# The x blocks of a hybrid decoder layer: which buffer each one shares, and at which step its parts are done

**Profile.** One profiled execution on the slowest core, in us unless ns is written; L12 is line 12 of the kernel. 1 busy time (PEld: TensorE's weight loads), 2 busy tenths in 40 slices (PEclk: granted clock), 3 DMA queues, 4 the chain that ended last, 5 costly groups with the idle time before them and its releaser, 6 DMA issues.

```text
span 380.0 us, 7472 instructions; the slowest of 8 cores (376.5 to 380.0 us)
## 1 busy us (share of the span) xinstructions
PE 360.8 (95%) x3024; PEld 347.5 (91%) x3024; DVE 191.1 (50%) x546; ACT 107.9 (28%) x214; POOL 1.8 (0%) x11
## 2 busy tenths in 40 slices
PE   0999998896999999999999999999999999999997
PEld 0999997895999999999989698999999999999997
DVE  1228879857899997879771230533222222210000
ACT  2323386535454234331168131213000000000000
POOL 0000000000000000000000000000000000000000
PEclk9999999998999999999999999999999999999999
DMA  7999998857797046030099965689999999999950
GB/s 181 312 338 342 325 324 293 277 188 213 227 194 231 3 121 235 1 121 1 2 258 327 307 236 167 204 270 280 295 294 288 303 277 295 290 270 277 310 163 14
DMA packets 24265, 86.00 MB, mean 226 GB/s; under 512 B 2948, under 2 KB 5124, under 8 KB 23832
## 3 DMA queue, kind: packets, MB, share of 16 engines
q1 hardware_dynamic: 23944, 84.87, 72.1%
q10 hardware_dynamic: 288, 0.66, 0.8%
HBM read 83.92 MB, written 7.08 MB: 239 GB/s over the span
## 4 chain that ended last, share of the span: by engine, by line
PE 78%; DMA 6%; DVE 6%; ACT 4%; SPq 3%; DVEq 2%; issue 1%; ACTq 0%
PE ps L526 46%; DMA raw<-weights 6%; PE ps L479 4%; PE ps L481 4%; PE ps L480 4%; PE ps L498 4%; PE ps L496 4%; PE ps L497 4%; PE ps L456 2%; SPq L358 1%; DVE conv L953 1%; PE ps L554 1%; PE ps L574 1%; DVE wlo L887 1%; ACT whi L702 1%
## 5 line engine op out<-in xcount | busy, mean ns | idle before, releaser
L526 PE MATMUL ps<-nx,raw 128*128 128x132 f32 x704 | 79.5, 276 | 0.0
L526 PEld LDWEIGHTS ps<-nx,raw 128*128 128x128 f32 x704 | 79.4, 190 | 0.0
L953 DVE SCALAR_TENSOR_TENSOR conv<-ubuf,vec,conv 128x128 f32<-128x128 f32 x240 | 71.1, 347 | 5.3 <-issue 1.0
L526 PE MATMUL ps<-xw,raw 128*128 128x162 f32 x256 | 38.7, 314 | 9.5 <-DMA raw<-weights 9.5
L526 PEld LDWEIGHTS ps<-xw,raw 128*128 128x128 f32 x256 | 38.0, 200 | 9.7 <-DMA raw<-weights 8.8
L526 PE MATMUL ps<-xn,raw 128*128 128x132 f32 x352 | 43.2, 281 | 1.0 <-DVE qT L938 1.0
L526 PEld LDWEIGHTS ps<-xn,raw 128*128 128x128 f32 x352 | 42.0, 194 | 2.3 <-DVE qT L938 1.4
L526 PE MATMUL ps<-ax,raw 128*128 128x132 f32 x352 | 39.8, 276 | 0.0
L526 PEld LDWEIGHTS ps<-ax,raw 128*128 128x128 f32 x352 | 39.7, 190 | 0.0
L479 PE MATMUL ps<-whi,xhi 128*128 128x256 f32 (+1 forms) x120 | 34.7, 289 | 0.0
L481 PE MATMUL ps<-whi,xlo 128*128 128x256 f32 (+1 forms) x120 | 33.6, 280 | 0.0
(11 more groups left out here) (174 smaller groups left out, 446.6 us busy)
## 6 DMA issues: line engine op xcount, KB each, us to landing
raw<-weights SPq DMA_DIRECT2D x127, 512.0 KB, 5.9
kvs<-cache SPq DMA_DIRECT2D x7, 584.0 KB, 7.7
xs<-x SPq DMA_DIRECT2D x4, 896.0 KB, 10.0
raw<-weights SPq DMA_DIRECT2D x8, 384.0 KB, 4.8
kcT<-kcT SPq DMA_DIRECT2D x1, 1152.0 KB, 11.3
vc<-vc SPq DMA_DIRECT2D x1, 1152.0 KB, 14.4
kvs<-cache SPq DMA_DIRECT2D x1, 1016.0 KB, 12.8
xg<-xg ACTq DMA_DIRECT2D x2, 324.0 KB, 6.7
```

The lines of the kernel that those rows point to most:

```text
L526: mm = T.matmul(bank(u), raw[n % NRAW][:, o:o + P], x[:, k, :], start=k == 0, stop=k == nk - 1)
L953: V.scalar_tensor_tensor(dst, src, w, dst, ALU.mult, ALU.add)
```

**Starting point.**

| what | before |
|---|---|
| time, 3 runs | 382.84, 414.51, 434.07 us; median 414.51 |
| profiled execution | 381.79 us, span 380.0 us; cores 376.5 to 380.0 us |
| granted TensorE clock, mean by core | 0.995 to 0.996 |
| busy share of the span | PE 95%, DVE (VectorE) 50%, ACT (ScalarE) 28% |
| one tap on VectorE (L953), 128x128 | 347 ns mean, x240 |
| load of one x block | 896 KB, 10.0 us from issue to landing (median of 4) |

**Computes.**

```python
xn = rms_norm(x, norm_w)                       # T = 1024 prompt tokens, 4 sample tokens per core
q, k, v, ua, ub, ga, gb = split(xn @ w_in)     # 3 groups of 4 heads, widths 64; D = C = 1024
q, k = rms_norm(q, q_norm_w), rms_norm(k, k_norm_w)
u = ua * sigmoid(ub)
c = causal depthwise conv(u, width 31)         # 31 "taps" per channel tile
A = dilated window attention(q, k, v; (128,1), (512,4), (2048,16)) @ w_att
B = silu(layer_norm(c)) @ w_conv_out
x = x + (sigmoid(ga) * A + sigmoid(gb) * B) @ w_out
x = x + (silu(g) * up) @ w_down                # g, up = rms_norm(x) @ w_gate_up
```

**Change tried.** Blocks 1 and 3 now share the first staging buffer, 2 and 4 the second (before: 2 and 3 the first, 1 and 4 the second), and the loads stand at other places of SyncE's queue with the waits that this needs. The tables of steps are new: which step splits which weight chunk, squares, folds, averages and scales which block. The fold of a block is done in two parts, in two steps. The number of taps per step is new (248 in all, as before). The split of the tokens before the own ones (xb) and the copies of q into qblk come one and two steps later.

```diff
@@ -126,23 +126,24 @@
 
 
 
-SPLIT_AT = {U_Q + 2: [0], U_Q + 3: [1], U_K0: [2], U_K0 + 1: [3], U_GB: [4], U_GB + 1: [5], U_GB + 7: [6], U_K1 + 2: [7],
+SPLIT_AT = {U_Q + 2: [0], U_Q + 3: [1], U_Q + 5: [2], U_K0 + 1: [3], U_GB + 3: [4], U_GB + 4: [5], U_K1: [6], U_K1 + 2: [7],
             U_V1 + 3: [8], U_K2: [9], U_K2 + 1: [10], U_K2 + 3: [11]}
-X_SQUARE = {6: 1, U_Q + 1: 2, U_V0 + 2: 3, U_GB + 2: 4}
-X_FOLD = {7: 1, U_Q + 2: 2, U_GB: 3, U_GB + 3: 4}
-X_MEAN = {9: 1, U_Q + 4: 2, U_GB + 2: 3, U_GB + 5: 4}
-X_RSQRT = {10: 1, U_Q + 5: 2, U_GB + 3: 3, U_GB + 7: 4}
-X_NORM = {9: (0, 0), 10: (0, 1), 12: (1, 0), 13: (1, 1), U_Q + 5: (2, 0), U_K0: (2, 1), U_GB + 4: (3, 0), U_GB + 5: (3, 1),
-          U_K1: (4, 0), U_K1 + 1: (4, 1)}
-X_HI = {11: 0, 14: 1, U_K0 + 1: 2, U_GB + 6: 3, U_K1 + 2: 4}
-X_LO = {11: 0, 15: 1, U_K0 + 1: 2, U_GB + 6: 3, U_K1 + 2: 4}
+X_SQUARE = {6: 1, U_K0: 2, U_V0 + 2: 3, U_K1 + 3: 4}
+
+X_FOLD = {7: (1, 0), 8: (1, 1), U_K0: (2, 0), U_K0 + 1: (2, 1), U_GB: (3, 0), U_GB + 1: (3, 1), U_V1: (4, 0), U_V1 + 1: (4, 1)}
+X_MEAN = {10: 1, U_K0 + 1: 2, U_GB + 3: 3, U_V1 + 1: 4}
+X_RSQRT = {11: 1, U_V0: 2, U_GB + 4: 3, U_V1 + 2: 4}
+X_NORM = {9: (0, 0), 10: (0, 1), 13: (1, 0), 14: (1, 1), U_V0: (2, 0), U_V0 + 1: (2, 1), U_GB + 5: (3, 0), U_GB + 6: (3, 1),
+          U_V1 + 3: (4, 0), U_V1 + 4: (4, 1)}
+X_HI = {11: 0, U_Q: 1, U_V0 + 2: 2, U_GB + 7: 3, U_V1 + 5: 4}
+X_LO = {11: 0, U_Q: 1, U_V0 + 2: 2, U_GB + 7: 3, U_V1 + 5: 4}
 
 TAP_ORDER = [(k, tau) for half in range(2) for tau in range(CW) for k in range(4 * half, 4 * half + 4)]
 
 
 def taps_in(s):
 
-    for to, n in ((KT, 0), (12, 4), (U_Q, 2), (U_K0, 1), (U_V0, 4), (U_GB, 5), (U_K1, 1), (U_V1, 7), (U_K2, 8)):
+    for to, n in ((KT, 0), (12, 2), (U_Q, 1), (U_K0, 2), (U_V0, 4), (U_GB, 3), (U_K1, 3), (U_V1, 10), (U_K2, 6), (U_V2, 10)):
         if s < to:
             return n
     return 8
@@ -227,7 +228,7 @@
     xs0 = at("xs0", [P, KT, XW], F32, kv0)
     (xs1, xoh, xol), end_x = region(kv2, ("xs1", [P, KT, XW], F32), ("xoh", [P, KT, P], F32R), ("xol", [P, KT, P], F32R))
     assert kv0 + size([P, KT, XW]) <= kv2 and end_x <= end_kv
-    xst = (None, xs1, xs0, xs0, xs1)
+    xst = (None, xs0, xs1, xs0, xs1)
 
     def vblock(n):
         return vb0[:, n, :] if n < VB0[1] else vb1[:, n - VB0[1], :] if n < VB0[2] else vb2[:, n - VB0[2], :]
@@ -340,15 +341,15 @@
     @block.sync
     def _(sp):
         def load_x(i):
-            if i == 2:
+            if i == 1:
 
                 sp.wait_ge(s_xw, KT)
                 sp.wait_ge(s_xsq, 1)
             if i == 3:
-                sp.wait_ge(s_xlo, 3)
-            if i == 4:
                 sp.wait_ge(s_xlo, 2)
                 sp.wait_ge(s_xb, 1)
+            if i == 4:
+                sp.wait_ge(s_xlo, 3)
             sp.dma_start(xst[i][:, :, :], a[f"x{i}"]).then_inc(s_xst[i], 16)
 
         def load_chunk(n):
@@ -378,15 +379,15 @@
                     sp.dma_start(t[:, :], a[name]).then_inc(s_qkw, 16)
             if n == 6:
                 sp.dma_start(xres[:, :, :], a["x0"]).then_inc(s_res, 16)
-            if n == 5:
+            if n == 8:
                 load_x(1)
-            if n == 12:
+            if n == 16:
                 load_x(2)
             if n == GB0 + 3:
+                load_x(3)
+                sp.dma_start(mask[:, :], a["mask"]).then_inc(s_mask, 16)
+            if n == GB0 + 7:
                 load_x(4)
-                sp.dma_start(mask[:, :], a["mask"]).then_inc(s_mask, 16)
-            if n == KV0[0] + 11:
-                load_x(3)
             if n == KV0[1] + 3:
                 sp.wait_ge(s_ut, 1)
                 sp.dma_start(a["utail"], ut[:, :, :, :]).then_inc(s_out, 16)
@@ -709,7 +710,7 @@
 
         def x_square(i):
             act.wait_ge(s_xst[i], 16)
-            act.wait_ge(s_xmean, i)
+            act.wait_ge(s_xmean, 1)
             A.activation(xsq[:, :, :, slice(*XM[i])], xst[i][:, :, :].rearrange("p k (r m) -> p k r m", r=NR), ACT.Square).then_inc(s_xsq, 1)
 
         def x_rsqrt(i):
@@ -814,7 +815,7 @@
                     act.preload_act_table_set("silu_and_others")
             if s in X_HI:
                 x_hi(X_HI[s])
-            if s == U_Q + 1:
+            if s == U_Q + 2:
                 xb_hi()
             for i in SPLIT_AT.get(s, []):
                 split_hi(i)
@@ -886,14 +887,16 @@
             dve.wait_ge(s_hi, i + 1)
             V.tensor_tensor(wlo[n % NRAW][:, :], raw[n % NRAW][:, :], whi[i % NW][:, :].bitcast(F32), ALU.subtract).then_inc(s_lo, 1)
 
-        def x_fold(i):
+        def x_fold(i, part):
             m = slice(*XM[i])
-            dve.wait_ge(s_xsq, i + 1)
-            for n in (4, 2, 1):
-                last = V.tensor_tensor(xsq[:, 0:n, :, m], xsq[:, 0:n, :, m], xsq[:, n:2 * n, :, m], ALU.add)
-                if n > 1:
-                    dve.drain()
-            last.then_inc(s_xfold, 1)
+            if part == 0:
+                dve.wait_ge(s_xsq, i + 1)
+                V.tensor_tensor(xsq[:, 0:4, :, m], xsq[:, 0:4, :, m], xsq[:, 4:8, :, m], ALU.add)
+            else:
+                dve.drain()
+                V.tensor_tensor(xsq[:, 0:2, :, m], xsq[:, 0:2, :, m], xsq[:, 2:4, :, m], ALU.add)
+                dve.drain()
+                V.tensor_tensor(xsq[:, 0:1, :, m], xsq[:, 0:1, :, m], xsq[:, 1:2, :, m], ALU.add).then_inc(s_xfold, 1)
 
         def x_norm(i, half):
             if i:
@@ -1071,17 +1074,17 @@
             for i in SPLIT_AT.get(s, []):
                 split_lo(i)
             if s in X_FOLD:
-                x_fold(X_FOLD[s])
+                x_fold(*X_FOLD[s])
             if s in X_NORM:
                 x_norm(*X_NORM[s])
             if s in X_LO:
                 x_lo(X_LO[s])
-            if s == U_Q + 2:
+            if s == U_Q + 3:
                 xb_lo()
             for _i in range(n - n // 2):
                 tap(taps_done)
                 taps_done += 1
-            if s == U_GB:
+            if s == U_GB + 2:
                 dve.wait_ge(s_qblk0, 1)
                 dve.drain()
                 for hh in range(2):
```

**Estimate beforehand.** The prediction took TensorE, busy for 95% of the span, as the bound. Its terms, 5 + 1.2 - 2 - 1 = 3.2 us off 382.8 us, gave 379.6 us, with a range of 374.5 to 384.5 us.

**After the run.** Run time went up by 2.9%.

| what | before | after |
|---|---|---|
| times compared | 381.81, 382.84 us | 393.39 to 394.52 us (4 runs, median 394.3) |
| ratio to before, 95% interval | | 1.0293 [1.026, 1.0327] |
| profiled execution: span, cores | 380.0 us, 376.5 to 380.0 | 392.7 us, 385.2 to 392.7 |
| granted TensorE clock by core | 0.995 to 0.996 | 0.978 to 0.991 |

The kernel became slower by 2.9%. In some executions some cores show a mean granted clock of 0.92, whatever the kernel; the times and spans compared here leave those runs or cores out.

What follows compares the result with a forecast made beforehand.

Steps and rivals of the forecast that it cites:

- Splitting the fifth key/value chunk later: Before block 3's mean: split behind the fold returns gaps of 3.3 and 0.4 us and most of the clock's 1.7 us, about 5 us.
- The change acts on the gaps before that: TensorE is nearly full from about 100 us; idle gaps and lower clock between 60 and 100 us total 7.9 us.
- Block 4's subtraction lands just at the start of K2: At the start of K2: a new wait, charged 0.5 us.
- the mean of block 2: TensorE's mean now comes right behind block 2's fold: a new wait, charged 0.5 us.
- Sixteen more taps in gb: About 5 us more VectorE work before block 3's scalings and subtraction; K1's second unit waits, charged 2 us.
- some 2 us: With the added gb taps and block 4's fold gone from that stretch, VectorE ends this much later.
- the forecast's way to the slower side: VectorE, tap-packed in gb and K1, delays block 3 and 4 subtractions 4 to 5 us each; clock drops; 390.5 us; slower 0.05.
- Block 2's steps leave the q units: In q: half of the 1.5 us gap goes, perhaps half of the next; together 1.2 us gained.
- most of 1.7 us: Last stretch of 60 to 100 us: granted clock of 0.83 costs 1.7 us, mostly regained within the about 5 us.

**Why the prediction was wrong.**

Forecast were 379.6 us and a range of 374.5 to 384.5 us; measured were 394.3 us, 2.9% slower. The main cause: the new places of loads and steps made three waits of TensorE, on the slowest core of 5.7 us in GLU and q (2.4 + 3.3), 5.7 us before K1's second unit and 4.1 us at the mean of block 4 and the start of K2 (1.2 + 2.9), each followed there by a lower clock. With only these places mended (block 4's load two chunks later, block 4's steps two earlier, block 1's steps later), the mean span of the cores at a clock above 0.96 fell from 389.1 to 379.6 us, against 379.0 us for the kernel before. Alone, on another chip, the three took 1.012, 1.013 and 1.019 times the kernel before. Each shortened the stage where it acts by 3 to 5 us against the other two; these gains overlap, so they don't divide the 10 us.

- **Splitting the fifth key/value chunk later, with block 3's load "ahead of that chunk's", was to give "about 5 us" back.** The step that failed first. The gap at the mean of block 3 did go. But the load of block 4 now stood right ahead of the same chunk, and it waited 13.3 us for xlo of block 2, which the change had itself moved from 73.4 to 85.7 us. The chunk was split at 96.4 us instead of 85.9 us, and VectorE came to xlo of block 3 at 108.1 instead of 101.0 us. With block 4's load alone moved two chunks back, the wait before K1's second unit was 1.0 to 2.5 us by core, where 1.7 to 5.3 us were with that load left in place on the same chip. And block 3's load had stood right ahead of the chunk before the change too, and had not been what held it: in that trace it was issued at 75.5 us, while the chunk waited until 81.3 us for its ring buffer, which V0's matmuls were still reading. The Trainium skill ("DMA: Bandwidth & Descriptors", section "Queues, rings and completion order") says that each DMA engine consumes the descriptors of a ring in order; the trace agrees so far that block 4's 896 KB landed 6.8 us after their issue and the chunk, issued 0.4 us behind them, 8.2 us after its own, where 4.5 us had been enough.
- **"The change acts on the gaps before that", counted between 60 and 100 us alone.** The second failure. It also moved block 1's load three chunks back, to reuse a buffer, while its square stayed at step 6. ScalarE waited 6.7 us there; TensorE waited 5.7 us behind it, and q came 3.6 us late. The forecast had no term for the first 60 us. With block 1's steps alone later, the first square of q came 3.0 us earlier than in the kernels with one of the other repairs on that chip (mean of eight cores). With all three repairs 1.1 us of the wait at q stay.
- **"Block 4's subtraction lands just at the start of K2", charged with 0.5 us, as was the mean of block 2.** The mean of block 2 waited 0.8 us; for block 4 it was the right place and the wrong size. Block 4's square moved from gb to the end of K1, its xlo began at 144.6 instead of 114.6 us, and TensorE waited 1.2 us at the mean and 2.9 us before K2. With block 4's steps alone two earlier, the wait before K2 was gone.
- **Sixteen more taps in gb were to cost 2 us at "the second unit of K1".** A wait there was foreseen. Block 4's fold, which leaves that stretch, took 2.3 us on VectorE, so 5 us of taps less that fold is nearer 3 us than the "some 2 us" of the forecast; with the three repairs 3.2 us stay. But the tap layout was not the cause of the loss: with the old taps alone the kernel took 1.032 times the time before, and both waits stayed at 4.1 us on the slowest core. That the remaining 3.2 us are the taps' is not shown, as fewer taps on top of the repairs were not run. So the forecast's way to the slower side, VectorE packed with taps at 390.5 us, named the places of two waits and not their reason.
- **"Block 2's steps leave the q units", a gain of 1.2 us.** Hidden in the changed kernel by the wait in front of q, and the same move delayed xlo of block 2, for which block 4's load waited. With the three repairs the last q unit is squared at 60.7 us against 63.1 us before, while the first comes at 51.9 against 51.3 us (means of eight cores): a gain is there, of 2.4 us by the end of q.
- **The clock.** The forecast took back most of 1.7 us; instead three more waits were followed by a lower clock. After the wait of 5.7 us the matmuls over 328 columns took 0.47 us each, where those over 320 columns had taken 0.31 us, and the granted clock of 110 to 112 us was 0.50, the lower level of 1.2 GHz; from 114 us on it was 1.00, the full 2.4 GHz. The Trainium skill ("TensorE: Matmul & The Clock Gate", section "Part 1: The HAM clock gate") describes a gate that halves the clock of an idle array and releases it with activity; these rows agree. Not every wait had this price: on one core of the changed kernel 3.5 us of waiting at the same place left the clock at 1.00.

**What to carry to other kernels.**

In a queue that issues in order, ask of every load that is moved what it waits for and which transfer stands right behind it: a block that was first used more than 33 us after its issue held up a chunk for which ScalarE was waiting 3 us after that issue. When a load moves later, move the steps that use its data with it, on every in-order engine, or all the work behind them waits too. A forecast from the gaps of the kernel before misses those that the change makes; follow each moved block from its load to its first use in the new order.

**What the runs showed of the hardware that was not expected.**

One chip granted clocks of 0.81 to 0.92 between 20 and 60 us and of 0.81 to 0.87 from 260 us to near the end, with TensorE busy for most of it (four kernels with parts of the change, slowest core of each); the kernel before took 405.6 us (median) there against 381.8 and 382.8 us in the runs it was first measured by. Low clock in the GLU stage also hides part of a wait, as TensorE then reaches it later: on a core at 0.81 from 20 to 70 us the changed kernel showed no wait in GLU or q at all, on four cores of the same run with a mean clock of 0.98 to 0.99 3.7 to 5.1 us.
